# Moving the conv operands from SBUF to SBUF in 16 pieces a slab, with x and the result laid out by block and half of the conv weights built on GpSimd

### Which function is being tuned?

```python
def layer(x, hist_a, hist_b, ...):
    h = rmsnorm(x, g_mix)
    z = jnp.einsum('btd,dc->btc', h, w_in)
    b_gate, c_gate, v, glu_val, glu_gate = jnp.split(z, 5, axis=-1)
    conv_a, new_a = causal_dwconv(c_gate * v, hist_a, conv_a_w)      # width 3
    y_a = b_gate * conv_a
    u_b = glu_val * jax.nn.sigmoid(glu_gate)
    conv_b, new_b = causal_dwconv(u_b, hist_b, conv_b_w)             # width 31, per channel
    y_b = jax.nn.silu(layernorm(conv_b + conv_b_bias, ln_b_g, ln_b_b))
    x = x + jnp.einsum('btc,cd->btd', jnp.concatenate([y_a, y_b], axis=-1), w_out)
    h2 = rmsnorm(x, g_ffn)
    f = jax.nn.silu(jnp.einsum('btd,df->btf', h2, w_gate)) * jnp.einsum('btd,df->btf', h2, w_up)
    x = x + jnp.einsum('btf,fd->btd', f, w_down)
    return x, new_a, new_b
# then a final rmsnorm; x, u and c*v histories are returned too
```

### Which lines change?

u is written into a staging tile `ust` with room for 8 columns of history ahead of each phase; the history itself is kept in the small tile `uth`. As soon as a block of u is there, SyncE moves it to the tile of the convolution, one DMA for each pair of phase and channel quarter, 32 partitions each, 16 for a slab. The result goes back in the same way. In the last group the sample tokens are moved with 16 further DMAs a slab in each direction. The partition order of the convolution is now (phase, channel) instead of (channel, phase). The DRAM tensors `U_d`, `V_d` and `VS_d` are gone.

x is read, and the result is written, from one tensor laid out by block, so that each partition's part of a DMA is one run. The conv weights of quarters 2 and 3 are built on GpSimd, those of 0 and 1 on VectorE. `acc` shares its place with `cvp`. In the output projection of block 1, the statistics of block 0 are taken after unit 2 instead of unit 0, and the normalisation of block 0 is applied in the last four steps, two slices a step. A few buffers have four places instead of two (`us32`).

```diff
@@ dve_program, glu
+                before = u_before(g, j)
+                if before is not None:
+                    w.wait_ge(*after("u4_in", *before))
...
+                slot = ust[:, u_slot(g, j), :, :]
+                if bi == 0:
+                    w.wait_ge(*after(*(("usave", g - 1, j) if g else ("u0",))))
+                    e.tensor_copy(slot[:, :, 0:HIST], uth[:, j, :, :])...
-                if before is not None:
-                    w.wait_ge(*after("u_st", *before))
...
-                    if j >= 2:
-                        w.wait_ge(*after("us_st", g, j - 2))
...
+                if bi == NB - 1 and g < NG - 1:
+                    e.tensor_copy(uth[:, j, :, :], slot[:, :, N:N + HIST])...
@@ pe_program
-                        if dc == 0 and bi:
+                        if dc == 2 and bi:
                             stat(g, "n2", 0)
@@ act_program
-                    w.wait_ge(*after("v_st", *((g, j - 2) if j >= 2 else (g - 1, j + 2))))
+                    w.wait_ge(*after("cb_in", *((g, j - 2) if j >= 2 else (g - 1, j + 2))))
...
-                        if bi == 1 and dc == 0:
+                        if bi == 1 and dc == 3:
                             root(g, "n2", 0, bcr)
@@ dve_program
                         for cj in range(1, 4):
-                            for q in range(3):
+                            for q in range(2):
                                 build_conv_weights(g, cj, q)
...
-                    if dc:
-                        apply_h(g, "n2", 0, dc - 1)
-                apply_h(g, "n2", 0, 7)
+                    if dc >= 4:
+                        for kc in range(2 * (dc - 4), 2 * (dc - 3)):
+                            apply_h(g, "n2", 0, kc)
@@ pool_program
                         for cj in range(1, 4):
-                            build_conv_weights(g, cj, 3)
+                            for q in (2, 3):
+                                build_conv_weights(g, cj, q)
@@ sp_program
+            def move_u(g, j, bi):
+                N, Ts = GROUPS[g][1:3]
+                f0, f1 = phases(g, bi)
+                name = "u4_in%d" % u4_slot(g, j)
+                before = u4_before(g, j)
+                if before is not None:
+                    w.wait_ge(*after("conv", *before, 3))
+                w.wait_ge(*after("u", g, j, bi))
+                w.wait_ge(*after("uhist", g, j))
+                for p in range(f0, f1):
+                    for q in range(4):
+                        ends = [("u4_in", g, j)] if (p, q) == (P - 1, 3) else []
+                        e.dma_start(out=U4[32 * p:32 * p + 32, u4_slot(g, j), q, 0:HIST + N].bitcast(F32),
+                                    in_=ust[32 * q:32 * q + 32, u_slot(g, j), p, 0:HIST + N].bitcast(F32)).then_inc(sem[name], hit(name, *ends, by=16))
+                if Ts and bi == NB - 1:
+                    e.dma_start(out=nbp_o..., in_=ust[:, u_slot(g, j), :, N:N + HIST].bitcast(F32))...
+                    w.wait_ge(*after("us", g, j))
+                    name = "usm_in%d" % j
+                    for p in range(P):
+                        for q in range(4):
+                            ends = [("usm_in", g, j)] if (p, q) == (P - 1, 3) else []
+                            e.dma_start(out=usm[32 * p:32 * p + 32, j, 32 * q:32 * q + 32],
+                                        in_=us32[32 * q:32 * q + 32, j, 32 * p:32 * p + 32]).then_inc(sem[name], hit(name, *ends, by=16))
+                    e.dma_start(out=us_o[:, 128 * j:128 * j + 128], in_=us32[:, j, :])...
+            def move_cb(g, j):
+                N, Ts = GROUPS[g][1:3]
+                name = "cb_in%d" % j
+                for q in range(4):
+                    w.wait_ge(*after("convout", g, j, q))
+                    for p in range(P):
+                        ends = [("cb_in", g, j)] if (p, q) == (P - 1, 3) else []
+                        if Ts:
+                            e.dma_start(out=cbT[32 * q:32 * q + 32, j, P * N:P * N + 128]..., in_=cvos[32 * p:32 * p + 32, j % 2, q, :]...)...
+                        e.dma_start(out=cbT[32 * q:32 * q + 32, j, p * N:(p + 1) * N].bitcast(F32),
+                                    in_=cvo[32 * p:32 * p + 32, j % 2, q, 0:N].bitcast(F32)).then_inc(sem[name], hit(name, *ends, by=16))
...
-                store_u(g, 0)
-                store_u(g, 1)
-                load_u4(g, 0)
-                store_u(g, 2)
-                load_u4(g, 1)
-                store_u(g, 3)
-                load_u4(g, 2)
-                load_u4(g, 3)
-                store_v(g, 0)
-                store_v(g, 1)
-                load_cb(g, 0)
-                store_v(g, 2)
-                load_cb(g, 1)
-                store_v(g, 3)
-                load_cb(g, 2)
-                load_cb(g, 3)
+                units = glu_units(g)
+                for j, bi in units:
+                    if j < 3:
+                        move_u(g, j, bi)
+                for bi in range(NB):
+                    move_u(g, 3, bi)
+                for j in range(4):
+                    move_cb(g, j)
```

More of the change, by code:

```diff
@@ L86, in slab_down @@
     return g * PER_G + 14 + hf * 19 + 11 + dc
+NTOK = SEQ + NSEQ_S * TS
+BLOCK_AT = {}
+for _g, (_n0, _N, _Ts, _blocks) in enumerate(GROUPS):
+    for _bi, (_b0, _b1) in enumerate(_blocks):
+        BLOCK_AT[_g, _bi] = 8 * (P * _n0 + _b0)
 def glu_units(g):
@@ L162 @@
     + ["sq_done", "ln_done", "exp_done", "sig_done", "conv_out", "c_copied", "lnsq_done", "mean_done", "yb_done", "silu_done"]
-    + ["init_done", "h_done", "u_done", "us_done", "usnew_done", "wq_done", "cvhist_done", "cv_done", "ca_done",
+    + ["init_done", "h_done", "u_done", "uhist_done", "usave_done", "us_done", "usnew_done", "wq_done", "cvhist_done", "cv_done", "ca_done",
        "cvsave_done", "lnv_done", "lnx_done", "ya_done", "x_done", "f_done", "o_done"]
     + ["wbuild_done", "sum_done"]
-    + ["par_in", "wc_in", "mask_in", "hist_a_in", "hist_b_out", "nbp_out", "nap_out", "nas_out"]
+    + ["par_in", "wc_in", "mask_in", "hist_a_in", "hist_b_out", "nap_out", "nas_out"]
+    + ["nbp_out%d" % j for j in range(4)]
     + ["slab_in%d" % i for i in range(NSLOT)]
@@ L173 @@
     + ["y_end%d_%d" % (bi, h) for bi in range(NB) for h in range(4)]
-    + ["u_st%d" % j for j in range(4)]
     + ["u4_in%d" % i for i in range(NU4)]
@@ L178 @@
     + ["shist_in%d" % i for i in range(NU4)]
-    + ["v_st%d" % i for i in range(2)]
     + ["cb_in%d" % j for j in range(4)]
@@ L197, in build_nc @@
     wc_d = dt_in("wc", [128, 16 * NM * P])
-    mask_d = dt_in("mask", [128, 128])
-    ypT_d = dt_out("ypT", [D, SEQ])
-    ysT_d = dt_out("ysT", [D, NSEQ_S * TS])
+    mask_d = dt_in("mask", [128, 32])
+    y_d = dt_out("yT", [128, 8 * NTOK])
     nbh_o = dt_out("nbh_out", [NSEQ_S, (KB - 1 - TS) * GW])
-    us_o = dt_out("us_out", [4, 512, NSEQ_S * TS // P])
+    us_o = dt_out("us_out", [128, 4 * NSEQ_S * TS])
     nas_o = dt_out("nas_out", [128, 4 * (KA - 1) * NSEQ_S])
@@ L228, in build_nc @@
         U4 = sb("U4", [128, NU4, 4, HIST + 128 + NSEQ_S * SCOL], F32R)
-        ust = sb("ust", [128, NUS, TGMAX], F32R)
-        us32 = sb("us32", [128, 2, 128])
+        ust = sb("ust", [128, NUS, P, HIST + NMAX], F32R)
+        uth = sb("uth", [128, 4, P, HIST], F32R)
+        us32 = sb("us32", [128, 4, 128])
         usm = sb("usm", [128, 4, 128])
@@ L244, in build_nc @@
         wc = sb("wct", [128, 16, NM, P])
-        mask = sb("maskt", [128, 128])
+        mask = sb("maskt", [128, 32])
         epsb = sb("epsb", [128, 1])
@@ L434, in square @@
                 if which == "n1":
-                    for i in x_loads(g, bi, dc):
-                        w.wait_ge(*after("x_in", g, i))
+                    w.wait_ge(*after("x_in", g, x_loads(g, bi, dc)))
                 elif which == "n2":
@@ L622, in glu @@
                 n0, n1 = GROUPS[g][3][bi]
+                f0, f1 = phases(g, bi)
                 Tp = P * N
-                npr = min(n1, Tp) - n0
+                npr = (f1 - f0) * N
+                before = u_before(g, j)
+                if before is not None:
+                    w.wait_ge(*after("u4_in", *before))
+                    if before[0] == NG - 1:
+                        w.wait_ge(*after("nbp_out", before[1]))
+                slot = ust[:, u_slot(g, j), :, :]
+                if bi == 0:
+                    w.wait_ge(*after(*(("usave", g - 1, j) if g else ("u0",))))
+                    e.tensor_copy(slot[:, :, 0:HIST], uth[:, j, :, :]).then_inc(sem["uhist_done"], hit("uhist_done", ("uhist", g, j)))
                 w.wait_ge(*after("sig", g, j, bi))
                 w.wait_ge(*after("val", g, j, bi))
-                before = u_before(g, j)
-                if before is not None:
-                    w.wait_ge(*after("u_st", *before))
-                    if before[0] == NG - 1:
-                        w.wait_ge(*after("nbp_out", before[1]))
                 k, t = bank_of["val", g, j, bi], tmp_of["sig", g, j, bi]
```

(98 more changed lines are left out.)

47 lines of the change are left out of this document (15 added, 32 removed).

### Where does the old version spend its time?

The page is one execution under the profiler, slowest core; times in us unless marked ns, Lnnn a source line. Parts: engine busy times, 40 slices in busy tenths (PEclk is TensorE's granted clock), DMA queues, the critical chain, the costliest instruction groups (busy, mean ns, idle before and its releaser), DMA issues.

```text
span 929.6 us, 14762 instructions; the slowest of 8 cores (908.7 to 929.6 us)
## 1 busy us (share of the span) xinstructions
PE 847.6 (91%) x5040; PEld 833.2 (90%) x5040; DVE 414.8 (45%) x701; ACT 250.6 (27%) x509; POOL 211.9 (23%) x275
## 2 busy tenths in 40 slices
PE   3978988999999999898999999999679879999994
PEld 1768888999999999797999999999669879999994
DVE  1428586222221588857611222256576762232224
ACT  3212353110132332235311013233113541101122
POOL 1102124101141350303310114136012141111132
PEclk9978998999999999899899999999789999999998
DMA  9385765555755579588565575458965857577664
GB/s 242 98 277 176 207 229 181 181 176 170 223 190 185 156 220 293 181 229 269 181 213 167 157 246 192 153 160 246 260 165 134 286 172 236 185 208 268 214 196 133
DMA packets 78120, 187.22 MB, mean 201 GB/s; under 512 B 15952, under 2 KB 57552, under 8 KB 64336
## 3 DMA queue, kind: packets, MB, share of 16 engines
q0 software_dynamic: 25008, 149.17, 50.5%
q1 hardware_dynamic: 51408, 35.79, 13.7%
q10 hardware_dynamic: 1632, 1.31, 0.4%
HBM read 168.29 MB, written 18.68 MB: 201 GB/s over the span
## 4 chain that ended last, share of the span: by engine, by line
PE 78%; DMA 9%; DVE 6%; issue 3%; ACT 1%; SPq 1%; POOL 1%; DVEq 0%; ACTq 0%; POOLq 0%
PE ps L326 72%; PE ps L344 4%; DMA U_d<-ust 2%; DMA us_out<-us 2%; DMA wsl<-w 2%; DMA X<-xpT 1%; DVE hT L598 1%; DMA yfT<-VS_d 1%; DVE X L746 1%; DVE cw L618 1%; PE ps L316 1%; DVE X L605 1%; DMA usm<-us_out 1%; DVE yfT L618 1%; PE ps L357 1%
## 5 line engine op out<-in xcount | busy, mean ns | idle before, releaser
L326 PE MATMUL ps<-hT,wsl 128*128 128x384 f32 (+1 forms) x3072 | 522.1, 329 | 22.6 <-DVE us L640 9.0
L326 PEld LDWEIGHTS ps<-hT,wsl 128*128 128x128 f32 x3072 | 512.1, 190 | 29.3 <-issue 29.3
L326 PE MATMUL ps<-yfT,wsl 128*128 128x384 f32 (+1 forms) x1440 | 244.8, 331 | 1.3 <-DMA wsl<-w 0.8
L326 PEld LDWEIGHTS ps<-yfT,wsl 128*128 128x128 f32 x1440 | 243.1, 193 | 1.9 <-issue 1.9
L754 DVE TENSOR_TENSOR yfT<-ps,tmp 128x384 fp32r<-128x384 f32 (+1 forms) x132 | 70.6, 535 | 261.1 <-PE ps L326 261.0
L571 ACT ACTIVATE tmp<-ps 128x384 f32<-128x384 f32 (+1 forms) x132 | 62.3, 474 | 347.6 <-PE ps L326 345.7
L867 POOL DMA_DIRECT2D wsl<-w x107 | 58.4, 546 | 424.4 <-PE ps L326 411.8
L443 ACT ACTIVATE sq<-X 128x384 fp32r<-128x384 f32 (+1 forms) x144 | 70.4, 502 | 112.5 <-DVE X L760 59.2
L760 DVE TENSOR_TENSOR X<-X,ps 128x384 f32<-128x384 f32 x96 | 50.2, 529 | 93.2 <-PE ps L326 93.2
L598 DVE SCALAR_TENSOR_TENSOR hT<-X,par,bcr 128x384 fp32r<-128x384 f32 (+1 forms) x96 | 79.4, 867 | 24.3 <-ACT bcr L466 24.3
L900 POOL TENSOR_TENSOR acc<-acc,sq 128x384 f32<-128x384 f32 (+1 forms) x64 | 61.6, 971 | 26.8 <-ACT sq L443 25.7
(11 more groups left out here) (52 smaller groups left out, 336.4 us busy)
## 6 DMA issues: line engine op xcount, KB each, us to landing
wsl<-w POOLq DMA_DIRECT2D x107, 1024.0 KB, 6.3
wsl<-wd POOLq DMA_DIRECT2D x48, 704.0 KB, 5.1
X<-xpT SPq DMA_DIRECT2D x8, 768.0 KB, 17.1
ypT<-X SPq DMA_DIRECT2D x8, 768.0 KB, 9.7
U_d<-ust SPq DMA_DIRECT2D x8, 384.0 KB, 8.0
V_d<-cvo SPq DMA_DIRECT2D x8, 384.0 KB, 3.1
yfT<-V_d SPq DMA_DIRECT2D x8, 384.0 KB, 5.3
U<-U_d SPq DMA_DIRECT2D x4, 400.0 KB, 10.0
```

Of the source, the lines that this page charges most:

```text
L326: mm = e.matmul(ps[:, k, 0:n1 - n0], wsl[:, n % NSLOT, (kc * mw + m) * 128:(kc * mw + m + 1) * 128], src[:, kc, n0:n1], start=(kc == 0), s ...
```

### How fast was the old version?

| | before |
|---|---|
| time, median of 3 runs | 929.59 us (918.57 to 1002.25) |
| profiled execution, its own time | 931.14 us |
| profiled execution, span of its slowest core | 929.6 us (cores 908.7 to 929.6) |
| TensorE busy | 847.6 us (91%) |
| VectorE busy | 414.8 us (45%) |
| ScalarE busy | 250.6 us (27%) |
| GpSimd busy | 211.9 us (23%) |
| mean granted TensorE clock, slowest core | 0.962 |
| DMA packets, bytes | 78120, 187.22 MB |
| chain that ended last: TensorE, DMA, VectorE | 78%, 9%, 6% |

### Faster or slower?

New time over old: 1.177, so slower.

The changed kernel took 1090.49 us (median of 4 runs, 1081.46 to 1135.18), the kernel before 927.13 us in the same series: 1.177 times as long, with a 95% interval of 1.158 to 1.196. (The highest single runs of both kernels are disturbed ones and are not in the ratio.) The forecast was 935 us, in a range of 893 to 958.

What follows compares the result with a forecast made beforehand. The prediction took TensorE to bound the kernel, with waits around the convolution. From 929.6 us it took 19 us of gains and added 27 us lost in the last group, about 938; it predicted 935 us, range 893 to 958.

Steps and rivals of the forecast that it cites:

- the price of an issue: On SyncE: no DMA issued in less than 0.36 us, counted as 0.41 us with the gap, also for 32 partitions.
- The mechanism: Last group: sample pieces double the DMAs SyncE issues, to 264 taking 108 us; 27 us lost there.
- the 85 us that the forecast gave the stretch before: Last group before the change: from about 639 us, one unit ahead of the fin statistics, to 723.7 us.
- the first unit and the last landing: Last group: added to the 108 us of issues, they make the stretch about 112 us.
- The first two groups: Groups 1 and 2: the 128 pieces take 52 us of SyncE and mostly hide behind the projections.
- The gains: Outside the last group's glu and conv stages: 6.7 + 4 + 8, about 19 us gained.
- the wait of the first group for u to come back from DRAM: First group: TensorE's wait for ust goes away with the DRAM trips, 6.7 us gained.
- the waits for conv weights: TensorE's 13.0 us of waits around the convolution are eased, half counted; 4 us enter the sum.
- the statistics two units later: Output projection of block 1: moving back statistics that cost 10.9 us, 8 us counted as gained.
- the two waits that it laid to these trips: DRAM trips removed: 6.7 us wait for ust in the first group, 9.0 us for us in the last.
- The other side: A 32-partition piece costs SyncE 0.1 us; nothing is issue-bound, last group gains some 12 us, time near 899 us.

### Why was the prediction wrong?

**The main cause.** The change replaces a store and a load of a slab by 16 small DMAs each way, and one sequencer, SyncE, issues them all in order. An issue takes 0.59 to 0.63 us, 0.66 us from one to the next, whatever it carries. In the last group that is 272 DMAs one behind the other, 178 us with one pause of 4.4 us, where the whole stretch from the glu projections to the LayerNorm statistics had lasted 76 us; it became 186 us. In the first two groups 128 DMAs, 84 us, no longer hide in stretches of 73 and 74 us, which became 108 and 92. With the same bytes in 4 DMAs a slab the kernel took 921.09 us, 0.9966 of the kernel before, in place of 1090.49, and the three stretches took 78, 76 and 77 us. With the 16 pieces kept, and the conv weights and the order of the statistics put back, it took 1080.36 us.

**The step that failed: the price of an issue.** The prediction said that no DMA of SyncE is issued in less than 0.36 us, and counted 0.41 us with the gap, also for a piece of 32 partitions. The mechanism (issues in series on SyncE, worst in the last group) was right, the price too low by a factor of 1.6. The prediction took the lowest issue times of the kernel before for the price of every one. (The load from whose 0.37 us it read this carried 272 KB, not 256, which changes nothing.) The same timeline held others at 0.5 to 0.6 us, and the store of u, the transfer nearest in kind, was among them:

```profile
668.20 0.53 SPq L983 DMA_DIRECT2D U_d<-ust  x1
668.78 0.61 SPq L986 DMA_DIRECT2D nbp_out<-ust  x1
669.49 0.52 SPq L992 DMA_DIRECT2D us_out<-us  x1
```

With 0.66 us in the same sum the last group alone would have lost about 264 x 0.66 = 174 us, less the 85 us that the forecast gave the stretch before, and 3 us for the first unit and the last landing: some 92 us in place of 27. The whole sum would have come to 929.6 - 19 + 92, about 1003 us, so this step is the largest single one but not all of it.

**The first two groups.** The prediction let the 128 pieces of a group take 52 us and mostly hide behind the projections. They take 84 us, longer than the stretch of 73 or 74 us, and the stretches grew by 35 and 18 us. This is the same mis-sized price: by the sum, 128 pieces at 0.41 us would have fitted, though no run here shows such an issue.

**What SyncE's series holds up was not followed through.** The prediction took the last landing as the only thing that counts. The waits of the changed kernel show three other chains that hang on the same queue: the evictions, whose buffer is freed by the landing of two slabs back and no longer by a short store; the new sample columns that VectorE places in order (58.9 us of waiting on the slowest core); and behind VectorE the weight builds, on which TensorE waits for 28.4 us in all. In the last group most of this falls inside the 178 us of SyncE's series and spreads the idle time of TensorE over the stretch; how much each chain costs by itself was not measured.

**The clock was left out.** In the last stretch the mean granted clock was 0.68 where it had been 0.91, while TensorE stood idle again and again. 18 conv matmuls of 288 columns, core 0 of the changed kernel after a wait of 12.2 us, and then core 0 of the kernel before in its busy stretch (start us, us, what, idle before):

```profile
786.38 4.66 PE L340 MATMUL ps<-U,cw 128*128 128x288 f32 x18 [12.20 <-DVE cw L610]
```

```profile
681.30 2.56 PE L344 MATMUL ps<-U,cw 128*128 128x288 f32 x18
```

The granted clock was 0.50 over the 4.66 us and 1.00 over the 2.56 us, the two levels of TensorE's clock (1.2 and 2.4 GHz). The kernel before has such a group too, 4.66 us at 674.25 after a wait of 4.66 us, but only one in this stretch, against three. In the last stretch busy time grew by 72.62 - 63.69 = 8.9 us; the other 101 of the 110 us are idle time. In the first stretch it grew by 77.72 - 66.15 = 11.6 us, at a clock of 0.85 in place of 0.98, and in the second by 0.8 us. So some 21 of the 163 us are busy time, most of which the clock can account for, and 142 us are idle time: the clock is not the main cause, but in the first group it may be as much as a third of the loss.

**The gains.** The forecast counted 19 us of gains outside the glu and conv stages of the last group: the wait of the first group for u to come back from DRAM, the waits for conv weights (its 4 us are half of the 7.1 us outside the last group, not of all 13.0) and the statistics. On balance they were not there. With the DRAM trips kept and all the rest of the change made, the kernel took 933.86 us, 1.009 of before: the statistics two units later took 9.5 us off one wait, and the normalisation squeezed into the last four steps put 9.0 us on another; and the waits for conv weights built on VectorE grew from 13.0 + 3.8 to 20.8 us. (The waits for the statistics' sum of squares and for the normalised slices show the same exchange with the 16 pieces: 6.2 and 6.1 us in the old order, 1.2 and 9.7 in the new.) The DRAM trips themselves were worth little: 0.9966 with four DMAs a slab against 1.009 with the trips is about 1.2%, or 11 us, for doing without DRAM at a price of 4 issues a slab. The forecast had 6.7 + 9.0 us for the two waits that it laid to these trips, so of this term the size came out not far off. It was in part luck: the two waits were read on the slowest core, and core 0 of the kernel before has neither of them.

**The miss put together.** The forecast's sum was 938 us, the measured time 152 us more. About 65 us of that are the price in the last group (92 in place of 27), 53 us the first two groups, 18 us the rest of the 110 us that the last group lost, and 19 us the missing gains. These come from one core and from differences of medians, so that they add up (155 us) only roughly.

**The other side.** The forecast's alternative, some 899 us, needed a piece of 32 partitions to cost SyncE a quarter of a full one, 0.1 us; a DMA of 32 partitions costs the same as one of 128, 0.59 against 0.62 us.

**What stays open.** The slowest core of the changed kernel is 22 us behind core 0. Most of it lies in the FFN of the second group, which took core 5 157 us (500 to 657) at a granted clock of 0.83, and core 0 139 us (501 to 640) at 1.00. TensorE was busy for at least 156 us of the 157 and for all of the 139. Core 4 shows the same 0.83 in that stretch, core 6 shows 1.00. In two other runs of the same kernel, 1081.46 and 1083.5 us, all cores ended between 1069 and 1082 us, and so they did with the 16 pieces and the old weights, so this is no fixed part of the change. Why the clock fell on two cores there is not explained by these runs, and it widens the interval of the result.

The longer waits for conv weights have a part that the traces do show: a build on VectorE that begins while GpSimd is inside an operation of its own can take up to 3.3 us instead of 1.36. What the half and half split costs by itself was not run.

### What carries over to other kernels?

Count DMAs before bytes: multiply their number by the issue time of the nearest transfer in the trace, per sequencer and per stage, and compare with the length of that stage. Take the typical issue, not the shortest. If the layout needs many small pieces, a store to DRAM and one rearranged load can be cheaper than going from SBUF to SBUF (here 933.86 against 1090.49 us), and a second sequencer helps only as far as the engine behind it has nothing of its own to do.

A buffer that was freed by a store and is now freed by the last of a series of pieces becomes a wait of its own; so does every engine that takes its work in order behind such a piece.

### What did the runs show of the hardware?

- A DMA from SBUF to SBUF takes its sequencer about 0.6 us, for 32 or 128 partitions, 4 KB or 96 KB, on SyncE and on ScalarE. The medians over all cores, by kind of transfer, are 0.58 to 0.63 us for 32 partitions on SyncE, 0.61 and 0.64 on ScalarE, and 0.54 to 0.62 for 64 or 128 partitions; single issues took up to 3.1 us. The Trainium skill, page "Perfetto Trace Analysis", section "DMA Instruction — HWDGE (DVE, Sync)", says that this recorded span ends when the sequencer is free again and does not hold the movement of the data; the trace agrees, with 0.6 us for the issue and 1.8 us to landing. The section also has a descriptor generator, shared by the DVE and Sync sequencers, that is locked for one user at a time; it does not name ScalarE. With SyncE and ScalarE issuing at once, the typical issue did not grow (0.63 us on SyncE, 0.60 and 0.65 us on ScalarE), so if the two share such a lock, it was held for at most a part of the 0.6 us here.
- Loads and stores between SBUF and DRAM were issued in 0.36 us in some forms and 0.5 to 0.6 us in others, in the kernel before, and single ones took much longer (8.59 us for one store of 16 KB); what makes the difference was not isolated.
- While SyncE issued the pieces of the conv output without a pause, the DMA engines moved only 14 to 16 GB/s between the weight loads and were nearly idle.
- A VectorE multiplication of 128 x 1152 elements takes 1.34 to 1.36 us when GpSimd is idle or starts later (1016 of 1016), and all 222 that took longer than 2.0 us (up to 3.35) began while GpSimd was inside an operation of its own, over all cores of the six profiled kernels. Another 106 began so too and took 1.34 to 1.96 us.
